# Forgetting attention on eight cores: the small TensorE blocks of a pair of heads issued in two groups, and a reordered post norm

### What is the reference?

```python
h = rmsnorm(x, ln_pre)
q, k, v, z, fl = split(h @ w_in)
cum = cumsum(log_sigmoid(fl + b_f))
logits = where(kpos <= qpos, q @ k.T * HD**-0.5 + cum[q] - cum[k], NEG_INF)
o = softmax(logits) @ v
y = (o * silu(z)) @ w_out
x = x + rmsnorm(y, ln_post)
gate = sigmoid(x @ ple_w_gate + ple_b_gate)
x = x + (p @ ple_w_proj) * gate
```

### What does the change do?

In each slot the three blocks of transposes, with the previous pair's gate transpose ahead of them, are issued one after the other after five fill groups; before, one or more fill groups lay between them. The two weighings of a pair stand together four fill groups later, and the rest of the fill groups follow. The splits that belong to the transposes follow the last one, and some weight splits, loads and masks change places with them. At the end, the scaling of Y's second bank (`y_scale`) moves on VectorE from inside the post norm's chain to behind the split of the first quarter of x1; one product on constants is issued by `keep_up` in place of four; and the bias of the third gate part is multiplied after the first two G groups, where it stood ahead of them.

```diff
--- before.py
+++ after.py
@@ -48,7 +48,7 @@
 FIRST_COLS, LATER_COLS = slice(0, CHUNK_W[0]), slice(CHUNK_W[0], 2 * CHUNK_W[0])
 FIRST_PARTS = (slice(0, 2 * P), slice(2 * P, 4 * P), slice(4 * P, T))
 WARM_UP = 13
-KEEP_UP = 4
+KEEP_UP = 1
 HALVED = (1, 2)
 X_PIECES = [(k, part) for k in range(1, KT)
             for part in ((slice(0, HALF), slice(HALF, T)) if k in HALVED else (slice(0, T),))]
@@ -145,6 +145,7 @@
 
 
 LEAD = 4
+TO_TURNS, TO_WEIGHINGS = 5, 4
 
 
 EXTRA = ([], [], [], [("E", 1, 0), ("Y", 0, 0)], [("Y", 1, 0), ("Y", 0, 1)], [("Y", 1, 1)])
@@ -172,6 +173,15 @@
 
     def load(*units):
         out.extend(("load", UNIT[u]) for u in units)
+
+    def turns(pr):
+        nonlocal out
+        if pr:
+            out += [("gate_turn", pr - 1)]
+        out += [("turn", pr, 0), ("turn", pr, 1), ("turn", pr, 2)]
+        if pr:
+            out += [("gate_split", pr - 1)]
+        out += [("turn_split", pr, r) for r in range(3)]
 
     split(*(("Q", 1, i) for i in range(KK)))
     out += [("group", "Q", 0, k) for k in range(KT)] + [("q_drain", 0)]
@@ -194,35 +204,23 @@
         out += [("reduce", pr), ("bias", pr + 1), ("exp", pr)]
         if pr == PAIRS - 2:
             load(("E", 0, 0))
-        fill(1)
-        if pr:
-            out += [("gate_turn", pr - 1), ("gate_split", pr - 1)]
-        if pr < PAIRS - 2:
-            split(*EXTRA[pr][0:1])
-        else:
-            split(("Y", 1, 2))
-            out += [("mask", pr + 1)]
-            load(("G", 0, 0))
-        fill(3)
-        out += [("turn", pr, 0), ("turn_split", pr, 0)]
-        fill(1)
-        out += [("turn", pr, 1), ("turn_split", pr, 1)]
-        fill(1)
-        out += [("turn", pr, 2), ("turn_split", pr, 2)]
+        fill(TO_TURNS)
+        turns(pr)
+        out += [("mask", pr + 1)]
         if pr == PAIRS - 2:
             break
-        out += [("mask", pr + 1)]
+        load(*LOADS[pr])
+        split(*EXTRA[pr][0:1])
+        fill(TO_WEIGHINGS)
+        out += [("weigh", h0), ("v_split", h1 + 1), ("weigh", h1), ("gate", pr)]
         split(*EXTRA[pr][1:])
-        load(*LOADS[pr])
-        fill(4)
-        out += [("weigh", h0), ("v_split", h1 + 1)]
-        fill(2)
-        out += [("weigh", h1), ("gate", pr)]
-        fill(4)
-
+        fill(2 * KT - TO_TURNS - TO_WEIGHINGS)
+
+    split(("Y", 1, 2))
+    load(("G", 0, 0))
     split(("Y", 0, 3))
     load(("G", 0, 1))
-    fill(6)
+    fill(2 * KT - LEAD - TO_TURNS)
     out += [("k_drains",), ("weigh", h0), ("v_split", h1 + 1), ("weigh", h1), ("gate", pr)]
     split(("Y", 1, 3), ("E", 0, 0))
     load(("G", 0, 2), ("G", 0, 3))
@@ -233,20 +231,15 @@
     split(("G", 0, 0))
     load(("G", 1, 0), ("G", 1, 3))
     out += [("exp", pr)]
-    fill(1)
-    out += [("gate_turn", pr - 1), ("gate_split", pr - 1)]
     split(("G", 0, 1))
     load(("G", 1, 1))
-    fill(3)
-    out += [("turn", pr, 0), ("turn_split", pr, 0)]
-    fill(1)
-    out += [("turn", pr, 1), ("turn_split", pr, 1)]
-    fill(1)
-    out += [("turn", pr, 2), ("turn_split", pr, 2), ("p_split",), ("root_table",)]
+    fill(TO_TURNS)
+    turns(pr)
+    out += [("p_split",), ("root_table",)]
     split(("G", 0, 2))
     load(("G", 1, 2))
     split(("G", 0, 3))
-    fill(3)
+    fill(TO_WEIGHINGS)
     out += [("weigh", h0), ("weigh", h1), ("gate", pr)]
     fill(1)
     out += [("fill", "E", 0, 0, 0), ("gate_turn", pr), ("gate_split", pr), ("fill", "E", 0, 1, 0)]
@@ -256,11 +249,13 @@
     for q in range(QUARTERS):
         out += [("x1_split", q)]
         if q == 0:
-            out += [("gate_bias", 2)]
+            out += [("y_scale",)]
         if q + 2 < QUARTERS:
             out += [("x1_sum", q + 2)]
         split(*(("G", 1, i) for i in ((), (0, 1), (2,), (3,))[q]))
         out += [("group", "G", 0, 2 * q + k) for k in range(2)]
+        if q == 0:
+            out += [("gate_bias", 2)]
         if q + 2 < QUARTERS:
             out += [("x1_turn", q + 2)]
     out += [("sigmoid_table",), ("finish", 0)]
@@ -1140,9 +1135,6 @@
                     mean, root, inv, work_, factor = (ycol[:, i:i + 1] for i in range(2, 7))
                     dve.wait_ge(y_squared, 2)
                     ts(mean, ycol[:, 0:1], ycol[:, 1:2], EPS, ALU.add, ALU.add).then_inc(ycol_dve, 1)
-                    stt(out=quarters(yg[:, half(1)]), in0=quarters(ps[:, Y_BANK[1]]), scalar=-0.5, in1=g_post_b[:, 2:4],
-                        op0=ALU.mult, op1=ALU.mult).then_inc(y_scaled, 1)
-
                     dve.wait_ge(ycol_act, 1)
                     nc.vector.reciprocal(inv, root).then_inc(ycol_dve, 1)
                     dve.wait_ge(ycol_dve, 2)
@@ -1150,6 +1142,9 @@
                     dve.wait_ge(ycol_dve, 3)
                     stt(out=factor, in0=work_, scalar=-3.0, in1=inv, op0=ALU.add, op1=ALU.mult).then_inc(ycol_dve, 1)
                     dve.wait_ge(ycol_dve, 4)
+                elif what == "y_scale":
+                    stt(out=quarters(yg[:, half(1)]), in0=quarters(ps[:, Y_BANK[1]]), scalar=-0.5, in1=g_post_b[:, 2:4],
+                        op0=ALU.mult, op1=ALU.mult).then_inc(y_scaled, 1)
                 elif what == "x1_sum":
                     n = a[0]
                     if n == 0:
```

### Where does the old version spend its time?

The page is one execution under the profiler, slowest core; times in us unless marked ns, Lnnn a source line. Parts: engine busy times, 40 slices in busy tenths (PEclk is TensorE's granted clock), DMA queues, the critical chain, the costliest instruction groups (busy, mean ns, idle before and its releaser), DMA issues.

```text
span 291.1 us, 4343 instructions; the slowest of 8 cores (288.5 to 291.1 us)
## 1 busy us (share of the span) xinstructions
PE 283.2 (97%) x1684; PEld 247.9 (85%) x1684; DVE 139.4 (48%) x274; ACT 146.4 (50%) x225; POOL 127.3 (44%) x78
## 2 busy tenths in 40 slices
PE   8989999999999999899999999999999999999894
PEld 8889999999999988788787878888787878877684
DVE  2565337114920374772635364373535454552782
ACT  4566696135311475846634334374544527655561
POOL 3000004820301133607855554649597865996300
PEclk9999999999999999999999999999999999999999
DMA  7999992372056259791421505052283707369601
GB/s 165 298 313 338 335 323 65 79 261 80 0 154 215 74 154 284 244 243 50 101 82 36 217 16 167 3 177 75 52 274 103 224 0 189 123 173 214 226 1 72
DMA packets 17444, 45.13 MB, mean 155 GB/s; under 512 B 2288, under 2 KB 3712, under 8 KB 17424
## 3 DMA queue, kind: packets, MB, share of 16 engines
q1 hardware_dynamic: 16688, 44.32, 49.9%
q10 hardware_dynamic: 432, 0.53, 0.9%
q0 software_dynamic: 304, 0.02, 0.2%
HBM read 44.25 MB, written 0.60 MB: 154 GB/s over the span
## 4 chain that ended last, share of the span: by engine, by line
PE 78%; DMA 7%; POOL 6%; ACT 3%; DVE 2%; SPq 1%; issue 1%; DVEq 0%; ACTq 0%
PE ps L678 37%; PE ps L616 29%; PE ps L750 4%; DMA v<-x_t 3%; DMA wraw<-w_units 2%; PE ps L716 2%; DMA v<-p_t 2%; PE ps L707 2%; POOL xh L549 2%; POOL xl L549 2%; PE ps L730 2%; PE ps L736 1%; POOL vs L549 1%; POOL lpcb L577 1%; POOL vs L581 1%; DVE vs L952 1%
## 5 line engine op out<-in xcount | busy, mean ns | idle before, releaser
L678 PE MATMUL ps<-xh,wsp 128*128 128x512 f32 x224 | 81.1, 413 | 0.0
L678 PEld LDWEIGHTS ps<-xh,wsp 128*128 128x128 f32 x224 | 42.2, 188 | 11.0 <-issue 2.5
L616 PE MATMUL ps<-wsp,xh 128*128 128x336 f32 (+2 forms) x192 | 45.7, 322 | 1.2 <-DVE wsp L952 1.2
L678 PE MATMUL ps<-xl,wsp 128*128 128x512 f32 x112 | 44.1, 394 | 0.0
L616 PEld LDWEIGHTS ps<-wsp,xh 128*128 128x128 f32 x192 | 33.2, 188 | 1.7 <-DVE wsp L952 1.5
L616 PE MATMUL ps<-wsp,xl 128*128 128x336 f32 (+2 forms) x96 | 30.8, 321 | 0.0
L914 ACT ACTIVATE lpcb<-lpcb,nmax 128x512 f32<-128x512 f32 x16 | 11.2, 725 | 26.1 <-DVE nmax L1102 26.1
L678 PEld LDWEIGHTS ps<-xl,wsp 128*128 128x128 f32 x112 | 21.3, 190 | 2.9
L581 POOL TENSOR_TENSOR vs<-v,vs 128x512 fp32r<-128x512 f32 x16 | 19.0, 1194 | 8.0 <-ACT vs L909 7.9
L577 POOL TENSOR_TENSOR lpcb<-lpcb,mask_sb 128x1024 f32<-128x1024 f32 x8 | 19.2, 2395 | 7.5 <-DMA lpcb<-scratch 7.5
L1071 DVE TENSOR_TENSOR ps<-ps,rstd_b 128x512 f32<-128x512 f32 x14 | 9.7, 696 | 26.1 <-PE ps L678 26.1
(11 more groups left out here) (199 smaller groups left out, 607.9 us busy)
## 6 DMA issues: line engine op xcount, KB each, us to landing
wraw<-w_units SPq DMA_DIRECT2D x29, 512.0 KB, 6.3
lpcb<-w_units SPq DMA_DIRECT2D x12, 512.0 KB, 6.4
lpcb<-x_n SPq DMA_DIRECT2D x8, 512.0 KB, 9.3
lpcb<-scratch SPq DMA_DIRECT2D x8, 512.0 KB, 5.6
v<-x_t SPq DMA_DIRECT2D x5, 512.0 KB, 12.0
lpcb<-scratch SPq DMA_DIRECT2D x16, 128.0 KB, 3.0
wraw<-w_units SPq DMA_DIRECT2D x4, 384.0 KB, 6.6
wraw<-w_units SPq DMA_DIRECT2D x4, 320.0 KB, 8.2
```

The source lines that it names most:

```text
L616: m = mm(ps[:, t, 0:w], (xh, xl)[S_HALF[e]][:, k, t * P:(t + 1) * P], w_cols(u, M_HALF[e], slice(k % 2 * w, (k % 2 + 1) * w)), start=(k == ...
L678: i = mm(into, lhs, rhs, start=(first and e == 0 and kind != "G"), stop=(last and e == MMS - 1))
```

### How long did it take before?

| what | value |
|---|---|
| time, median of 3 runs | 293.62 us (293.01 to 294.42) |
| the profiled execution's own time | 292.88 us |
| span of its slowest core | 291.1 us (cores: 288.5 to 291.1) |
| mean granted TensorE clock | 0.997 to 1.000 |
| TensorE (PE) busy | 283.2 us, 97% |
| VectorE (DVE) busy | 139.4 us, 48% |
| ScalarE (ACT) busy | 146.4 us, 50% |
| GpSimd (POOL) busy | 127.3 us, 44% |

### What did the forecast say?

The prediction took TensorE, busy 97% of the span, to bound the kernel. Joining (0.1 to 0.3 us) and the end (0.1 to 0.3 us) summed to 0.4 us less: 293.2 us, range 291.6 to 294.4.

### Faster or slower?

Slower: a run takes 1.1% more time than it did.

The changed kernel takes 297.68 us (median of 6 runs, beside 293.56 us before); the ratio is 1.011, with a 95% interval of 1.0079 to 1.0142. The kernel is slower, and the forecast of 293.2 us (291.6 to 294.4) missed it. The profiled execution took 297.11 us. Its core spans and mean granted clocks follow.

The account below looks back on a forecast made before the run.

Parts of the forecast that it names:

- the regrouping is worth only what it takes off TensorE's own stream: In the slots: TensorE, busy 97% of the span, goes from block to block without a wait, so only its own time counts.
- the three idle products: At the end: three idle products of four go, saving about 0.7 us of 1.0 us.
- Joining small blocks: In the slots: joined blocks cost what their weight loads cost, wherever they stand; 0.1 to 0.3 us gained over all slots.
- the tempting 2.3 us: In the slots: joining at 29 places would save a 0.08 us gap each, 2.3 us; the prediction rejected this sum.
- The end: First quarter ready about 0.7 us sooner; VectorE's later third-quarter split takes back 0.6 us; some 0.1 to 0.3 us left.
- both small terms: Joining over all slots, 0.1 to 0.3 us, and the end, 0.1 to 0.3 us; together 0.4 us less.
- The named danger: Turn splits burst on VectorE behind the K drain; TensorE waits 0.4 us in eight slots: 296.4 us; slower given 0.1.

### Why was the prediction wrong?

It forecast 293.2 us, a gain of 0.1%, and the kernel became 1.1% slower (297.68 us, ratio 1.0079 to 1.0142).

**The main cause is GpSimd's order in the seventh slot.** The change moved the split of one block of output weights from before the last mask to behind it. The mask needs a transfer that lands late. Before, GpSimd filled this wait with the split; after, it stood idle for 4.87 us on core 7 and did the split of 2.4 us later. It had no slack from there on, so the split of p (the operand that is multiplied with its projection near the end) came at 266.67 us instead of 261.70 us. TensorE waited for it on six of eight cores, 0.4 to 2.3 us, where it had not waited at all before. With only this order put back, the changed kernel's ratio fell from 1.011 to 1.0043; cores at full clock then took 289.6 us instead of 291.6 us. With only this move made in the kernel before, the ratio was 1.0051 (1.0024 to 1.0078), and cores at full clock took 291.2 us instead of 289.9 us. The trace shows GpSimd taking its instructions in the order given, with the moved split's input ready at 244.5 us and unused behind a mask that starts at 247.36 us. The Trainium skill says the same under "PSUM — Partial Sum Buffer", section "Engine vs sequencer instructions": the queue of GpSimdE is strict FIFO.

**The failed step** is the sentence that the regrouping is worth only what it takes off TensorE's own stream. The sum had terms for TensorE and VectorE and put GpSimd's reordered list at nothing without looking at it; what stood there was a wait of up to 2.3 us. Its signs were in the trace before: GpSimd ran without a gap from 241.14 us to p's split on core 7, and the last mask started right behind the split, on some cores after a wait of up to 0.9 us for its transfer even so. An engine at 44% of the span had its chain at the end full.

**A second cause is TensorE's clock.** The prediction counted the three idle products (products on constants that fill TensorE's time) as 0.7 us saved and did not ask what they hold up. At full clock they are worth about that, but the clock is not kept without them. With only them removed from the kernel before, the ratio was 1.0033 (1.0003 to 1.0062, just clear of 1), and 38 of 80 cores had a mean granted clock under 0.995, against 3 of 144 in the kernel before. On one core of each kernel the window with the wait read 0.73 instead of 1.00; the clock fell to its lower level, 1.2 GHz, around the wait for the first quarter of x1. With them back, and the slot's order too, it was 1 of 72, against 20 of 64 with the order back alone. In time this bought nothing that is clear of noise (ratio 1.0034 for 1.0043), since with the scaling moved the three products cost 0.66 us on every core. The Trainium skill, "TensorE: Matmul & The Clock Gate", section "What's actually happening", states that the clock has two states, 1.2 and 2.4 GHz, set by how busy the engine has been; the trace agrees, as two windows of 4 us on one core of the changed kernel with four idle products read 0.50 and undisturbed ones 1.00. The time is that of the slowest of eight cores, so a fall on nearly half of the cores is paid in most executions: with one idle product alone, the mean core span rose by 0.1 us (290.1 to 290.2), but the mean of the slowest core's by 1.0 us (291.4 to 292.4). The idle products alone do not repair the changed kernel: with four of them it still took 297.37 us, ratio 1.0114 (1.0037 to 1.0192), and 10 of 32 cores had a low clock. The late GpSimd work costs clock as well: with the seventh slot's move alone 15 of 80 cores had a low clock, against 10 of 184 in the kernel before beside it. How much of the 1.1% goes by the wait and how much by the clock is therefore not separated; on the slowest core of the profiled execution each took 2.3 us.

**What was right.** Joining small blocks was forecast at 0.1 to 0.3 us over all slots, not the tempting 2.3 us, because the trace already held a joined pair that cost as much as two lone ones. Measured: 0.08 to 0.09 us less in an undisturbed slot (16.52 us for 16.61), nearly all of it from the transposes (three joins, about 0.03 us each), and about 0.20 us over all slots on six of the eight cores, after 0.37 us of new wait in the sixth. The end was forecast to gain 0.1 to 0.3 us, since a later quarter of x1 would eat most of the 0.7 us. On cores whose clock held, the stretch from the first bias product to TensorE's last product took 15.88 us instead of 16.02 us, 0.14 us less. So both small terms came out, 0.34 us together for the forecast 0.4 us; with the seventh slot's order put back, cores at full clock took 0.3 us less than before.

**What the right sum hid.** It took the gain of the end as one net figure, and its two halves work against each other. Removing the three idle products alone shortened that stretch by 0.48 us on a core at full clock. Moving the scaling and the bias, with all four idle products in place, lengthened it by 0.52 us: the split of the third quarter on VectorE came 0.73 us later behind the scaling. So these two moves were a loss by themselves.

**The named danger was the wrong one.** Weighings waiting for the burst of turn splits, put at 0.4 us in each of eight slots, showed once on one core of the changed kernel's profiled execution, with 0.3 us.

**What stays open.** With the slot's order and the four idle products both back, the kernel was still 1.0034 (1.0008 to 1.006) times the one before. On cores at full clock that is 0.3 us, and the profiles account for it: 0.52 us lost by the moved scaling and bias, less 0.20 us gained in the slots. The rest, in the slowest core only, was not traced, and the scaling and the bias were not tried apart. One more wait was seen and not followed: the transfer of the bias rows, issued by GpSimd just ahead of p's split, held TensorE for 0.5 to 1.65 us on four of eight cores with the end changed alone and for 0.6 us on three in the changed kernel, and on none in the kernel before. It landed 6.3 to 8.8 us after its issue in these two profiles, and 6.6 to 7.7 us in the one before.

### What carries over to other kernels?

When one list orders all engines, read a change to it once per engine: for each instruction that waits on a transfer, ask what ran in that wait before and whether it still stands in front of it. An engine at half load is no proof of slack; look at whether it is idle between the moved instruction and the next point at which the bounding engine needs it. Before idle products are cut, look at the clock of every core and of several executions, because with eight cores the time follows the unluckiest one. Where a forecast nets a gain against a loss, run the gain without the loss: here the removed products were worth 0.48 us at full clock and the moves of scaling and bias took back most of it.

### What did the runs show of the hardware?

The clock fell without a long pause: removing 0.7 us of idle products, beside a wait of 0.6 to 0.8 us, took the low clock from 2% to 47% of the cores, and it did so on different cores from one execution to the next. On the eight profiled cores of that kernel the stretch from the first bias product to the last product took 16.8 to 17.1 us where the clock fell, and 15.3 to 15.5 us where it held. Small transposes and weighings cost nearly the same apart and together: of the gap of 0.08 us behind a lone block, a join gives back about 0.03 us for transposes and 0.01 us for weighings. The same 512 KB transfer, issued at 239.0 us on core 3 and 239.6 us on core 7 of the changed kernel, landed after 5.0 us on the one and after 7.7 us on the other, which waited.
